# A diffusion trunk on 8 cores: a woven prologue, divisors on another engine, and fillers in another order

**Trace summary.** How to read it: one execution, slowest core, us unless ns; L and a number is a source line. 1 busy time by engine, 2 the same in 40 slices (tenths; PEclk the granted TensorE clock), 3 DMA queues, 4 the chain that set the end, 5 groups by cost and what they waited for, 6 DMA issues and landing times.

```text
span 4160.2 us, 51332 instructions; the slowest of 8 cores (4082.8 to 4160.2 us)
## 1 busy us (share of the span) xinstructions
PE 3341.5 (80%) x18244; PEld 1555.3 (37%) x18244; DVE 2162.1 (52%) x3422; ACT 1251.8 (30%) x1884; POOL 311.1 (7%) x407
## 2 busy tenths in 40 slices
PE   1578856877899966877899767778998888888996
PEld 1123323444344422323444322223444454554442
DVE  0354145445555634255555685545556455557558
ACT  2232122456211331334211435652113212104111
POOL 1000000000000000000000000000000131330000
PEclk8556877889789987988999988888999898999998
DMA  9312653110755362541855222007552211225211
GB/s 185 89 50 90 124 96 45 27 21 1 106 85 84 51 122 38 89 76 31 133 92 91 46 51 41 21 1 119 85 89 62 43 41 26 47 64 102 41 31 61
DMA packets 247388, 280.68 MB, mean 67 GB/s; under 512 B 14946, under 2 KB 223875, under 8 KB 247140
## 3 DMA queue, kind: packets, MB, share of 16 engines
q0 software_dynamic: 184880, 200.19, 31.4%
q1 hardware_dynamic: 62260, 77.22, 6.2%
HBM read 442.36 MB, written 26.28 MB: 113 GB/s over the span
## 4 chain that ended last, share of the span: by engine, by line
PE 62%; DVE 15%; DMA 11%; issue 7%; ACT 5%; DVEq 0%; SPq 0%; POOL 0%; ACTq 0%; POOLq 0%
PE psall L574 18%; PE psall L748 16%; DVE rec L2425 4%; PE psall L1874 3%; PE psall L1236 3%; PE psall L930 3%; PE psall L1967 3%; PE psall L1259 2%; DMA ring<-ada_w 2%; PE psall L2026 2%; PE psall L1861 2%; DMA Hscr<-hst 2%; PE psall L2008 2%; DMA ring<-mlp_w 2%; PE psall L945 2%
## 5 line engine op out<-in xcount | busy, mean ns | idle before, releaser
L748 PE MATMUL psall<-hT,ring 128*128 128x512 bf16 x3072 | 695.4, 390 | 43.5 <-DMA ring<-mlp_w 22.0
L574 PE MATMUL psall<-ring,uT 128*128 128x512 bf16 x3072 | 681.6, 385 | 9.7 <-DVE x L867 9.7
L2195 ACT ACTIVATE PT<-psall 128x1024 bf16<-128x1024 f32 (+4 forms) x480 | 461.3, 1009 | 439.8 <-PE psall L1967 204.8
L789 ACT ACTIVATE r<-psall 128x512 f32<-128x512 f32 x384 | 228.7, 598 | 967.1 <-PE psall L748 956.5
L657 DVE TENSOR_TENSOR psall<-psall,gate_bc 128x512 f32<-128x512 f32 x480 | 322.2, 695 | 324.0 <-PE psall L574 323.5
L748 PEld LDWEIGHTS psall<-hT,ring 128*128 128x128 bf16 x3072 | 305.5, 100 | 423.7 <-issue 106.7
L574 PEld LDWEIGHTS psall<-ring,uT 128*128 128x128 bf16 x3072 | 302.7, 99 | 381.8 <-issue 49.7
L835 DVE TENSOR_TENSOR uT<-r 128x512 bf16<-128x512 f32 x320 | 221.4, 692 | 396.1 <-ACT r L789 396.1
L1874 PE MATMUL psall<-ring,hT 128*128 128x512 bf16 x1056 | 281.3, 422 | 40.0 <-ACT qTc L2107 15.5
L867 DVE TENSOR_TENSOR x<-psall,x 128x512 f32<-128x512 f32 x384 | 237.4, 680 | 0.0
L2425 DVE RECIPROCAL rec<-psall 128x512 f32<-128x512 f32 x48 | 161.2, 3358 | 114.3 <-PE psall L2029 105.2
(11 more groups left out here) (207 smaller groups left out, 3914.9 us busy)
## 6 DMA issues: line engine op xcount, KB each, us to landing
ring<-mlp_w POOLq DMA_DIRECT2D x64, 1024.0 KB, 11.8
ring<-ada_w POOLq DMA_DIRECT2D x48, 1024.0 KB, 18.1
ring<-da_w_qkv POOLq DMA_DIRECT2D x14, 1024.0 KB, 13.9
ring<-na_w_qkv POOLq DMA_DIRECT2D x14, 1024.0 KB, 13.1
tab<-na_tab POOLq DMA_DIRECT2D x16, 768.0 KB, 6.3
Ht<-Hscr SPq DMA_DIRECT2D x96, 128.0 KB
Hscr<-hst SPq DMA_DIRECT2D x80, 128.0 KB
gate_bc<-gate_rows SPq DMA_DIRECT2D x16, 512.0 KB
```

Of the source, the lines that this page charges most:

```text
L574: m = pe.matmul(k.ps[:, b, :], lhsT=lhs(kc), rhs=slot[:, kc, :], start=(kc == 0), stop=(kc == 7))
L748: m = pe.matmul(k.ps[:, b, :], lhsT=slot[:, kc, mb * 128:(mb + 1) * 128], rhs=k.hT[:, kc, tb * 512:(tb + 1) * 512], start=(kc == 0), stop= ...
L789: act.activation(k.r32[:, r % 4, :], k.ps[:, b, :], AF.Relu).then_inc(*k.act_did.up("r", i, r))
L2195: act.activation(a.PT[:, n % 4, :, 0:width], k.ps[:, p:p + 2, 0:width], AF.Exp, scale=0.125).then_inc(*k.act_did.up("P", i, run, n))
```

**Timings so far.**

| | before |
| --- | --- |
| median of three runs | 4156.66 us (4132.03 to 4318.73) |
| profiled execution | 4161.22 us, span 4160.2 us |
| TensorE (PE) busy | 3341.5 us, 80% |
| VectorE (DVE) busy | 2162.1 us, 52% |
| ScalarE (ACT) busy | 1251.8 us, 30% |
| from 0 to 525 us: TensorE, VectorE, ScalarE busy | 335.35, 160.18, 137.25 us; granted clock 0.72 |
| taps, L930, passes in f32 | 160, 1069 ns mean |
| ScalarE, 128x512 out of PSUM in f32 (L789) | 598 ns mean |

**Task.**

```python
def hyena_filters_fft(L, w1, b1, w2, b2, freq, w3, log_decay):
    t = jnp.arange(L) / L
    ...
    hid = jnp.sin(freq * (emb @ w1 + b1))
    hid = jnp.sin(freq * (hid @ w2 + b2))
    window = jnp.exp(-jnp.exp(log_decay) * t[:, None])
    filt = ((hid @ w3) * window).reshape(L, HY_ORDER, 2, D_MODEL)
    fwd, bwd = filt[:, :, 0], filt[:, :, 1]
    two_sided = jnp.concatenate([fwd, zeros, bwd[:0:-1]], axis=0)
    return jnp.fft.rfft(two_sided, axis=0)
...
def mha_block(qb, k, v, scale):
    p = softmax_f32(jnp.einsum("bqhd,bkhd->bhqk", qb, k) * scale)
    return jnp.einsum("bhqk,bkhd->bqhd", p, v)
...
for i in range(DEPTH):            # 4 layers; mixers: differential, neighbourhood, grouped-query, Hyena
    mod_p = jnp.split((silu_ctx @ ada_w[i] + ada_b[i])[:, None, :], 6, axis=-1)
    mod_s = jnp.split((silu_c @ ada_w[i] + ada_b[i])[:, None, :], 6, axis=-1)
    hp, hs = modulate(xp, mod_p[0], mod_p[1]), modulate(xs, mod_s[0], mod_s[1])
    op, os_ = mixer(hp, hs)       # attention: latent tokens also read cached context keys
    xp = layer_norm(DN_ALPHA * xp + mod_p[2] * op, ln_g[i, 0], ln_b[i, 0])
    xs = layer_norm(DN_ALPHA * xs + mod_s[2] * os_, ln_g[i, 0], ln_b[i, 0])
    xp, xs = ...                  # squared-ReLU MLP with the other three modulation parts
```

**Modification.**

- Prologue: one list (`start_plan`) weaves the taps of the next filter block, the spectra of this one, the modulation products and the turns of the input. The sine layers of both lengths run once, at the start; length 1024 comes before length 256; the four DFT matrices stay in their slots, the modulation weights have two slots of their own, and the staging buffers of the spectra go from 2 to 4.
- Attention: the second half of the context projections moves into the context core; fillers are placed by step in three parts (ahead, between the first scores and the values, and between pieces), and scores are issued one piece further ahead at the start of a latent step. Staging buffers of the state outputs go from 2 to 4, for which the context core uses 2 instead of 4 buffers of exponentials.
- Divisors: in neighbourhood and grouped-query attention the reciprocal on VectorE becomes Ln and Exp(-x) on ScalarE. In differential attention the turned context outputs are copied by ScalarE.
- Hyena: the token transposes (`zt`) of a block move into the last pieces of the inverse of the block before.
- The MLP is not touched by the diff.

```diff
+            a.stg2 = sbuf(k, "stg2", [128, 2, 512], F32)
...
-FILT_SLOTS = (0, 1, 2, 7)
+ADA_SLOTS = (8, 9)
...
+def start_plan():
+    def taps(n):
+        return [("tap", n, tch, j) for tch in range(BLOCKS[n][0] // 128) for j in range(2)]
+
+    def specs(n):
+        return [("spec", n, fch, mi) for fch in range(BLOCKS[n][0] // 128) for mi in range(2)]
+
+    extra = {3 + 4 * j: [("ada", j)] for j in range(12)}
+    for blk, (x0, at) in enumerate(((8, 24), (26, 36), (38, 50))):
+        extra.setdefault(x0, []).extend(("xn", 4 * blk + t) for t in range(4))
+        extra.setdefault(at, []).append(("tr", blk))
+    plan, g = taps(0), 0
+    for n in range(4):
+        ahead = taps(n + 1) if n < 3 else taps(4) + taps(5) + taps(6) + taps(7)
+        plan += ahead[:2]
+        for m, item in enumerate(specs(n)):
+            plan += [item] + ahead[m + 2:m + 3] + extra.get(g, [])
+            g += 1
+    for n in range(4, 8):
+        plan += specs(n)
+    return plan
+
+
+def spec_number(n, fch, mi):
+    return (16 * n if n < 4 else 64 + 4 * (n - 4)) + 2 * fch + mi
...
+def pe_tap(k, n, tch, j):
...
+    pe.matmul(k.ps[:, b, :], lhsT=f.h2T[:, c0:c0 + 128], rhs=f.w3s[:, n % 2, j, :], start=True, stop=True).then_inc(*k.pe_did.up("tap", n, tch, j))
...
+def pe_spec(k, n, fch, mi, mats):
+    pe, f = k.pe, k.f
+    Ln = BLOCKS[n][0]
+    nt = Ln // 128
+    b = k.banks.take(ALL7, "spec", n, fch, mi)
+    pe.wait_ge(*free_bank(k, "spec", n, fch, mi))
+    pe.wait_ge(*k.vec_did.at("dd", n, nt - 1))
+    if Ln == 1024:
+        w = mats[2 * (fch // 4) + mi]
+        pe.wait_ge(*landed(k, w))
+        mat, col = slot_view(k, w), fch % 4 * 128
+    else:
+        pe.wait_ge(*loaded(k, "C2S2", mi))
+        mat, col = (f.C2, f.S2)[mi], fch * 128
+    for tch in range(nt):
+        half, at = tap_place(n, tch)
+        m = pe.matmul(k.ps[:, b, :], lhsT=mat[:, tch, col:col + 128], rhs=(f.ee, f.dd)[mi][:, half, at, :],
+                      start=(tch == 0), stop=(tch == nt - 1))
+    m.then_inc(*k.pe_did.up("spec", n, fch, mi))
+    if n == 3 and fch in (3, 7):
+        k.pe_did.also("w", mats[2 * (fch // 4) + mi])
+    if fch == nt - 1 and mi == 1:
+        k.pe_did.also("specs", n)
...
+def act_spec(k, n, fch, mi):
+    act, f = k.act, k.f
+    q = spec_number(n, fch, mi)
+    b = k.banks.of("spec", n, fch, mi)
+    act.wait_ge(*k.pe_did.at("spec", n, fch, mi))
+    if q >= 4:
+        act.wait_ge(*loaded(k, "Hout", q - 4))
+    act.activation(f.hst[:, q % 4, :], k.ps[:, b, :], AF.Copy, scale=1.0 / BLOCKS[n][0]).then_inc(*k.act_did.up("hst", q))
+    k.banks.leave(k.act_did, "spec", n, fch, mi)
...
+def vec_tap(k, n, tch, j):
+    vec, f = k.vec, k.f
+    b = k.banks.of("tap", n, tch, j)
+    vec.wait_ge(*k.pe_did.at("tap", n, tch, j))
+    vec.wait_ge(*k.act_did.at("win", n, tch, j))
+    vec.wait_ge(*k.vec_did.now())
+    vec.tensor_tensor(f.FB[:, j, :], k.ps[:, b, :], f.win[:, j, :], ALU.mult).then_inc(*k.vec_did.up("FB", n, tch, j))
+    k.banks.leave(k.vec_did, "tap", n, tch, j)
+    if j == 0:
+        return
+    vec.wait_ge(*k.vec_did.now())
+    if tch == 0:
+        vec.memset(f.FB[0:1, 1, :], 0.0).then_inc(*k.vec_did.up())
+        vec.wait_ge(*k.vec_did.now())
+        if n == 1:
+            vec.wait_ge(*k.pe_did.at("fh", 1, 1024))
+            vec.wait_ge(*k.act_did.at("sin", 1, 1024))
+        if n >= 2:
+            vec.wait_ge(*k.pe_did.at("specs", min(n, 4) - 2))
+    half, at = tap_place(n, tch)
+    vec.tensor_tensor(f.ee[:, half, at, :], f.FB[:, 0, :], f.FB[:, 1, :], ALU.add).then_inc(*k.vec_did.up())
+    vec.tensor_tensor(f.dd[:, half, at, :], f.FB[:, 1, :], f.FB[:, 0, :], ALU.subtract).then_inc(*k.vec_did.up("dd", n, tch))
...
+    order = [(0, 0), (0, 1), (1, 0), (1, 1), (0, 2), (0, 3), (1, 2), (1, 3)]
+    after = dict(zip(order, order[1:]))
+
     def block(o, cb):
-        out = [("zt", o, cb, g) for g in range(3)]
+        out = [("zt", o, cb, g) for g in range(3)] if (o, cb) == (0, 0) else []
         out += [("F", o, cb, 0), ("F", o, cb, 1)]
         for u in range(12):
             if u + 2 < 12:
@@ -1157,6 +1238,8 @@
             out.append(("I", o, cb, u))
             if u == 8:
                 out.append(("E", o, cb, "c"))
+            if u >= 10 and (o, cb) in after:
+                out += [("zt",) + after[o, cb] + (g,) for g in ((0, 1) if u == 10 else (2,))]
         out.append(("E", o, cb, "l"))
         return out
 
@@ -1592,26 +1675,49 @@
...
+    plan, late, issued = [], {}, 0
+    early = kind == "da" and run == "l"
+
+    def parts(s):
+        out, heavy = ([], [], []), 0
+        for item in fill.get(s, []):
+            heavy += item[0] in HEAVY
+            out[min(max(heavy, 1), 3) - 1].append(item)
+        return out if early else (out[0] + out[1], [], out[2])
+
+    plan += parts(0)[0]
     for n, (s, at, of, segs) in enumerate(pieces):
-        if n + 2 < len(pieces):
-            plan.append(("S", run, n + 2))
+        if at == 0:
+            here = (parts(s)[0] if s > 0 and not early else []) + parts(s)[1]
+            between = spread(parts(s)[2], 0, of - (2 if early else 1)) if parts(s)[2] else {}
+        ahead = n + (1 if run == "c" else 3 if at == 0 else 2)
+        while issued < len(pieces) and issued <= ahead:
+            plan.append(("S", run, issued))
+            issued += 1
+            if at == 0 and issued == min(n + (2 if run == "c" else 3), len(pieces)):
+                plan += here
+                here = []
+        if at == 0:
+            plan += here
+        if early and at == of - 1:
+            plan += parts(s + 1)[0]
         plan.append(("AV", run, n))
         if at == of - 1:
             plan.append(("fin", run, s))
             if kind == "da":
-                gap = 1 if run == "c" else 3
-                late.setdefault(n + gap, []).append(("unit", run, s))
-                late.setdefault(n + gap + 1, []).append(("oT", run, s))
+                late.setdefault(n + (1 if run == "c" else 4), []).append(("unit", run, s))
+                late.setdefault(n + (3 if run == "c" else 7), []).append(("oT", run, s))
         plan += late.pop(n, [])
-        plan += fill.get(n, [])
-    for n in sorted(late):
-        plan += late[n]
-    return plan
+        plan += between.get(at, [])
+    return plan, [item for n in sorted(late) for item in late[n]]
 
 
 def spread(items, first, last):
@@ -1620,6 +1726,14 @@
     for m, item in enumerate(items):
         n = first + m * (last - first) // max(1, len(items) - 1)
         fill.setdefault(n, []).append(item)
+    return fill
+
+
+def over_steps(items, first, last):
+
+    fill, count = {}, last - first + 1
+    for m, item in enumerate(items):
+        fill.setdefault(first + m * count // len(items), []).append(item)
+    return fill
...
-        cq = rooted([("pt", "cq", hf, t) for hf in range(2) for t in ctx])
-        plan += cq[:12] + carry + cq[12:]
-        plan += rooted([("pt", "ckv", 0, t) for t in ctx]) + aff_c
-        q1 = rooted([("pt", "q", hf, t) for hf in range(2) for t in b1])
+        plan += rooted([("pt", "ckv", 0, t) for t in ctx])
+        plan += rooted([("pt", "cq", 0, t) for t in ctx]) + carry + aff_c
+        second = rooted([("pt", "cq", 1, t) for t in ctx])
+        q1 = [("tables",)] + rooted([("pt", "q", hf, t) for hf in range(2) for t in b1])
     else:
-        plan += [("pf", "qc", c, 0) for c in range(8)] + carry
-        plan += turned([("pt", "ck", hf, t) for hf in range(2) for t in ctx]) + aff_c
-        plan += [("pt", "cv", hf, t) for hf in range(2) for t in ctx]
+        plan += [("pf", "qc", c, 0) for c in range(4)]
+        plan += turned([("pt", "ck", 0, t) for t in ctx]) + carry
+        plan += [("pt", "cv", 0, t) for t in ctx] + aff_c + ([("lam",)] if kind == "da" else [])
+        second = [("pf", "qc", c, 0) for c in range(4, 8)]
+        second += turned([("pt", "ck", 1, t) for t in ctx])
+        second += [("pt", "cv", 1, t) for t in ctx]
         if kind == "da":
             q1 = turned([("pt", "q", hf, t) for hf in range(2) for t in b1])
         else:
             q1 = [("pf", "q", c, 1) for c in range(8)]
-    plan.append(("G", "ctx"))
-    plan += core_plan(kind, "c", spread(q1, 0, 15))
+    plan.append(("G", "core"))
+    core, left = core_plan(kind, "c", joined(over_steps(second, 0, 3), over_steps(q1, 4, 7)))
+    plan += core
     plan.append(("G", "all"))
     plan += [("cturn", m) for m in range(2 if kind == "gq" else 4)]
+    v0 = []
     if kind == "gq":
-        kv = rooted([("pt", "kv", 0, t) for t in lat])
-        plan += kv[:3]
-        kv = kv[3:]
+        plan += rooted([("pt", "kv", 0, t) for t in lat])
     elif kind == "da":
-        kv = turned([("pt", "k", 0, t) for t in lat])
-        plan += kv[:4]
-        kv = kv[4:] + [("pt", "v", 0, t) for t in lat]
+        k0 = turned([("pt", "k", 0, t) for t in lat])
+        plan += k0[:2] + left[:1] + k0[2:4] + left[1:] + k0[4:]
+        v0 = [("pt", "v", 0, t) for t in lat]
     else:
```

(151 more changed lines are left out.)

314 lines of the change are left out of this document (154 added, 160 removed).

**Estimate beforehand.** TensorE, busy 80% of the span, was taken as the bound: prologue 150, context staging 40, divisors 110, differential core 30 and Hyena 30 us sum to 360 us; with some given back, 3815 us, range 3710 to 3930.

**Effect.**

| | before | after |
| --- | --- | --- |
| median | 4144.34 us (4 runs) | 3704.43 us (4 runs, 3662.11 to 3851.57) |
| profiled execution | 4161.22 us | 3662.11 us |

The account below looks back on a forecast made before the run.

Parts of the forecast that it names:

- the 19 us taken off for new waits: Whole kernel: some of the 360 us is given back, since fillers moved between stages meet new waits.
- the prologue would be bound by TensorE: Prologue: woven filter stages are bound by TensorE; it ends near 355 us instead of 507.6 us, 150 us saved.
- 25.93 us for 30 tap passes: Prologue: pace of the f32 taps, read as at a high clock, making 160 passes 138 us.
- the 35 I took: Prologue: about 35 us of modulation, counted in the end near 355 us.
- 576: Prologue: matmuls of the spectra, 133 us at a pace of 33.20 us for 144.
- 110 us in two attentions: Latent steps: Ln and Exp on ScalarE for 48 divisors, scores further ahead, take 110 us of 164 us waiting.
- a higher clock: Whole kernel: denser work may also lift the granted clock, 0.83 to 0.88 in the cores; no time given.
- 40 us to staging and the moved half: Context projections: four staging buffers, and half of the pieces moved into the core, save about 40 us.
- the wider spacing: Differential attention core: gains 30 us by its wider spacing.
- nearly all of the 35.0 us that its transposes waited for a finished block: Hyena: transposes behind a finished block cost 35.0 us; moved inside the inverse, 30 us are taken.
- The way to the other side: Prologue taps and spectra serialise on VectorE and 80 stores, ScalarE's added 65 us delay exponentials: 4180 us; slower 0.01.

**Why the prediction was right in direction and too small in size.**

The forecast was 3815 us, 341 us below the time before; the comparison gives a ratio of 0.8864, or 471 us of 4144, and the median of 3704.43 us lies below the range of 3710 to 3930 us. The main cause of the measured gain is that TensorE now has other work in places where it waited for one chain: in the prologue (191 us) and at the ends of the steps in the latent cores of neighbourhood and grouped-query attention (130 us). The other parts of the three attentions gave 116 us, Hyena 24 us and the MLPs 11 us. The forecast was 130 us short: 41 us in the prologue, 66 us in the attentions, 11 us in the MLPs and the 19 us taken off for new waits, less 6 us in Hyena.

**That the prologue would be bound by TensorE was right; its length was mis-sized.** I forecast an end at 355 us and 150 us saved. It ends at 277.7 us, with TensorE busy for 253 of 279 us on the slowest core. Two readings failed, and they pull in opposite directions: the end was put 77 us too late, and the start of the count 39 us too late, so that the saving looks better forecast (150 for 191 us) than it was. The first: I took 507.6 us for the end of the prologue before, from the chain that ended last. On that core the first projection starts at 478.09 us (468.7 us in the median of the cores); the chain row is a later one. The second and larger: I took 25.93 us for 30 tap passes as the pace at a high clock. Stretches of the kernel before (stretch, its length, TensorE busy, granted clock, DMA share, GB/s), two of taps alone and one of spectra:

```profile
233.00:261.00 28.00, 27.64 (x32) 0.50 0.00 1
267.00:293.00 26.00, 26.00 (x32) 0.50 0.01 5
293.00:324.00 31.00, 31.00 (x140) 0.96 0.20 68
```

The taps (the products that make the filters) ran at a granted clock of 0.50, the 1.2 GHz level, and only the spectra near 2.4 GHz. Woven, both run at the full clock. The kernel after, a stretch of the prologue, and the chain within it (start us, us, what):

```profile
60.00:268.00 208.00, 202.57 (x1030) 1.00 0.76 137
```

```profile
105.09 1.91 PE psall L982 x4
107.00 1.83 PE psall L1001 x8
109.89 1.83 PE psall L1001 x8
```

From 107.00 to 109.89 us there are eight matmuls of a spectrum in 1.83 us and two tap passes in 1.06 us, so 0.53 us a pass: 160 passes cost 85 us, not 138. The modulation products were busy for 15 us, not the 35 I took. 355 - 53 - 20 = 282 us, within 5 us of the measured end. A third slip is small: the spectra take 544 matmuls in both traces, not 576, some 7 us less at the forecast's own pace. With only the modulation put back in front, the prologue ended 75 us later, all of it TensorE waiting for weights; with only the taps put behind the spectra, 42 us later. With both and the two staging buffers it took 406.5 us. The other 62 us up to 468.7 go with what stayed changed (one sine stage for both lengths, resident matrices, loads a block ahead). In the kernel before, TensorE waited 46.0 us for the taps' weights and 15.2 us for the second embedding, and after only 4.1 us for an embedding; with all three parts put back it still waited only 1.3 us for the taps' weights. That fits, but what stayed changed was not tried alone.

The Trainium skill, page "TensorE: Matmul & The Clock Gate", section "What's actually happening", says that an idle array sits at the lower clock and that activity releases it. The stretches above only half agree: TensorE was busy for 27.64 of 28 us and still had 0.50, so here the measurement decides.

**The divisors were sized right, and the step that failed is what I left at nothing beside them: the order of the fillers.** I forecast 110 us in two attentions for Ln and Exp on ScalarE in place of the reciprocal on VectorE, together with scores issued further ahead, put no gain at all against moving fillers in them, and then took 19 us off for new waits. With the divisors alone changed, the two attentions fell by 104.7 us. After, they fall by 209.5 us. With the reciprocal back on VectorE and everything else changed they fell by 152 us. The two causes overlap: the divisors are worth 105 us in the old order and 57 us in the new one, the rest 152 us with the slow reciprocal and 105 us with the fast divisors. In the two latent cores alone (277.5 + 276.8 us before, 211.3 + 213.1 us after) the divisors are worth 61 us in the old order and 26 us in the new one, and the order 104 us with the slow reciprocal and 69 us with the fast divisors. The end of a step of neighbourhood attention in the kernel before (start us, us, engine line op, with the idle time before it and its releaser):

```profile
1716.59 3.36 DVE L2425 RECIPROCAL rec<-psall 128x512 f32<-128x512 f32 x1
...
1720.05 0.69 DVE L2428 TENSOR_TENSOR qT<-psall,rec 128x512 bf16<-128x512 f32 x1
...
1720.89 0.41 PE L2026 MATMUL psall<-PT,V 128*64 128x512 bf16 x2 [3.62 <-DVE qT L2428]
```

and after:

```profile
1404.36 0.22 PE L2122 MATMUL psall<-PT,ones 128*64 128x128 bf16 x2
...
1404.52 3.58 PE L1967 MATMUL psall<-ring,hT 128*128 128x512 bf16 x8
...
1405.34 0.60 ACT L2321 ACTIVATE rec<-psall 128x512 f32<-128x512 f32 x1
...
1406.04 0.63 ACT L2324 ACTIVATE rec<-rec 128x512 f32<-128x512 f32 x1
...
1406.77 0.69 DVE L2566 TENSOR_TENSOR qT<-psall,rec 128x512 bf16<-128x512 f32 x1 [9.27 <-ACT rec L2324]
```

A projection (L1967) now stands in the gap, so TensorE has no idle time while the output is divided. (This one took 3.58 us at a granted clock of 0.57; eight such matmuls at 1.00 took 1.90 us.) With the fillers put back between pieces, the scores two pieces ahead again and the fast divisors kept, TensorE waited 16 times for 2 us in the latent core of neighbourhood attention, for an exponential that stood behind the divisors on ScalarE, and the core took 253.0 instead of 211.3 us. That is 42 us longer, more than the 32 us of waits: the granted clock in the latent core (median of the eight cores) was 0.877 before (277.5 us), 0.923 with the divisors alone (244.7 us), 0.916 with the fillers back and 0.972 after. Filling a gap pays twice, as the matmuls behind it run faster. The forecast named a higher clock as possible and put no time against it; in the whole kernel TensorE's busy time for the same matmuls fell by 172 us, 54 us of it in the prologue.

The Trainium skill, page "ScalarE: Activation LUTs", section "Table sets: the hidden batching unit", says that one table set holds both exp and ln. The trace agrees in that Exp follows Ln within 0.10 us (1405.94 to 1406.04) with exponentials before and behind.

**The context part of neighbourhood attention is only partly explained.** Projections and context core took 148.7 us before, 128.9 with the divisors alone and 89.5 after. Moving half of the projections into the core is not the reason, since 90.1 us stood with them in front again; nor mainly the number of staging buffers for the state outputs, since with two of them in place of four, in that same order, the two stretches took only 9 us more. Of the other 30 us, a single wait takes 16.2 us in the kernel before (start us, us, engine line op, with the idle time before it and its releaser):

```profile
1536.57 0.60 ACT L2124 ACTIVATE stg<-psall 128x512 f32<-128x512 f32 x1 [6.50 <-DMA st_na_v<-stg]
...
1538.88 1.94 ACT L2195 ACTIVATE PT<-psall 128x1024 bf16<-128x1024 f32 x2
...
1540.04 0.61 PE L1958 MATMUL psall<-qTc,kTc 64*128 64x256 bf16 x4 [16.16 <-ACT PT L2195]
```

TensorE stood for the first exponentials of the context core (L2195), and these stood on ScalarE behind the copies of the last state outputs (L2124), which waited 16.5 us in four waits for stores out of the two buffers. In that order all eight projections of the values come in a row. In the kernel that had two buffers and the projections in front, four projections of the queries and four of the keys stand between the first four and the last four; its copies waited 12.5 us for stores, 4.9 us at the longest, and TensorE had no such wait. That order was not tried alone on the kernel before; the rest is open.

**The differential attention fell by 36.7 us and not by 70.** I gave 40 us to staging and the moved half and 30 us to the wider spacing. Context projections and core fell by 29 us (71.6 + 100.0 to 43.2 + 99.4) and the part behind them by 13.5 us, but the latent core grew from 315.3 to 326.0 us, and its granted clock went from 0.892 to 0.866. So the 30 us for the wider spacing are the term that failed: no gain shows there, and the spacing was not undone alone. The four buffers brought 9 us of the 40: with two of them put back alone, the stage took 559.8 instead of 550.6 us. One first store still took 22.32 us to leave; from 300 to 323 us the core's DMA engines were busy throughout (mean share 1.07, 201 GB/s), and TensorE stood 21.5 us behind the copy that waited for it.

**Hyena** came close in size, 24.0 us measured for 30 forecast, and only in part by the mechanism. I took nearly all of the 35.0 us that its transposes waited for a finished block. TensorE's waits for that block fell only from 37.1 to 29.3 us, as most of them moved to the products behind the transposes; its waits for the transposed tokens fell from 11.6 to 2.8 us. No run undid this part alone.

**The way to the other side**, by which the stores of the spectra and ScalarE's added time would slow the kernel, did not come. In the prologue TensorE waited 9.8 us for the copies that feed the 80 stores, and its waits for exponentials in the whole kernel came to 43.0 us, against 40.7 us before.

**What to carry to other kernels.**

Price a wait by what stands in it and behind it: in the two latent cores, independent pieces put into the gap (with scores further ahead) were worth 104 us alone and cutting the chain from 3.36 to 1.23 us was worth 61 us alone, but both together only 130 us, clock of what follows included. Before a pace is read off the chain, read the granted clock of that same stretch; a pace at 0.50 taken for one at 1.00 cost this prediction 53 us. When two stages of different kinds follow each other block by block, weave them, and let the loads of a third hide under both.

**What the runs showed of the hardware that was not expected.**

Stretches of tap matmuls in f32 (64 rows, 512 columns) ran at a granted clock of 0.50 with TensorE busy throughout (27.64 of 28 us in one), four times in the kernel before; the 30 us ahead of the first also had 0.50, with TensorE busy for 7.52 us. Woven with bf16 spectra of 128 rows the same taps ran at 1.00 for 208 us. A row of taps alone is not slow in itself: with the taps behind the spectra, 14 us of them right after spectra ran at 1.00, and 0.51 came in the 14 us behind them, where TensorE was busy for 4.67 us. So what TensorE did just before matters; which property of the taps lets the lower clock persist was not separated.
